# Short convolution of the SSM branch on four 64x64 tiles of the array, two channel tiles at a time

## The chip, the cores and the metric

The kernel runs on the 8 NeuronCores of one Trainium2 chip. Each core works on one prompt of 2048 tokens and on 16 sample tokens; the cores exchange nothing. The metric is the device time of the slowest core in microseconds, lower is better.

## The reference

One layer of a hybrid decoder. All mixers read one projection of the normalised input, `xn @ w_in`. The part that the change touches is the short causal convolution in front of the state-space scan:

```python
def causal_depthwise_conv(u, hist, w):
    width = w.shape[0]
    seq = u.shape[1]
    full = jnp.concatenate([hist.astype(u.dtype), u], axis=1)
    out = full[:, 0:seq] * w[0]
    for k in range(1, width):
        out = out + full[:, k:k + seq] * w[k]
    return out, full[:, seq:]
...
    xbc_c, ssm_conv_new = causal_depthwise_conv(xbc, ssm_hist, ssm_conv_w)
    xbc_c = jax.nn.silu(xbc_c + ssm_conv_b)
    xs, bm, cm = jnp.split(xbc_c, [SSM_D_INNER, SSM_D_INNER + SSM_GROUPS * SSM_STATE], axis=-1)
```

`xbc` has 3072 channels (2048 of x, 512 of B, 512 of C) and the width is 4. Another branch has a convolution of width 3; its matmuls are not changed. The rest of the layer (scan, gated branches, cross-attention, merge, SwiGLU) and the sample tokens' step keep their computation.

## The kernel before

The 2048 tokens are worked on in four token tiles of 512 (`t`). `program_order` writes out one list of steps, and every engine's program walks through that list and does its own part of each step; semaphores tie the parts together, and each engine takes its instructions in that order. So the list is the schedule. `tile_order(t)` (line 239) writes one token tile: first the projection-and-convolution stage, then the scan mixed with other projections (`scan_order`, line 171, which spreads the steps of `filler` between the scan's), then the output projections, the merge, and the feed-forward block.

The projection-and-convolution stage has 24 channel tiles of 128 channels (`c`; 0 to 15 are x, 16 to 19 B, 20 to 23 C). For each:

- `xb`: TensorE makes the projection with 8 matmuls of 512 columns into a PSUM bank (line 809, by `proj512`, line 750). ScalarE copies it to one of two buffers `xb`, behind three columns of history (line 1276). VectorE writes that history, makes four diagonal 128 x 128 weights `dg` from the four taps (line 1617, `diag`, line 1543) and keeps the last three columns for the next token tile (`histB`, line 1629).
- `cv`: TensorE does the convolution as four matmuls, each with one diagonal against the buffer shifted by one column, adding up in one bank (line 817, the matmul is line 824). ScalarE applies SiLU with the channel's bias from there (line 1286): x into one of two halves of `sCt`, B and C into `BT` and `CT`.
- `xT` (c below 20): TensorE transposes four blocks of 128 x 128 (line 834), and ScalarE or VectorE by turns copies them to `xs_v` (part of `HB`) or `Btok`.

In the list, step `xb` of c is followed by `cv` of c - 1 and `xT` of c - 2. Banks are taken in turn from a ring of 8 (7 in token tile 0) by `take`, which also makes TensorE wait until the bank's last reader is done. The scan begins with `CB` (line 853), the product of B and C, which waits for all 24 SiLUs.

Weights come in slabs of up to 1 MB into three slots `WR`: in token tile 0, and for some slabs later, as f32 from `wpk` by POOL's queue (converted on the way, line 1944), else as bf16 from the scratch `wsc` by SP's queue (line 2099). A slab is loaded into a slot when TensorE has finished the slab three before it. In token tile 0 the stage also holds the memory tokens' norm, keys and values; in tiles 2 and 3 its first steps also hold the state update of some sample tokens (lines 1155 and 1161) and the final norm of the tile before.

The convolution's lines on TensorE:

```python
bank = take(RT[t], step, (S("silu"), n + 1))
pe.wait_ge(S("xb_cp"), n + 1)
pe.wait_ge(S("dg"), n + 1)
for k in range(4):
    ins = pe.eng.matmul(bank[:, :], dg[n % 2][:, k, :], xb[n % 2][:, k:k + T], start=k == 0, stop=k == 3)
ins.then_inc(S("cv_mm"), 1)
```

## Time and profile before

| what | us |
|---|---|
| median of 3 runs (2017.71 to 2020.85) | 2019.64 |
| profiled execution: span of its slowest core, core 0 (no other time is recorded for it) | 2015.5 |
| profiled execution: spans of the 8 cores | 1989.5 to 2015.5 |
| TensorE busy on core 0 | 1845.1 |
| VectorE, ScalarE, GpSimd busy | 980.9, 904.9, 431.5 |
| the stage in token tiles 0, 1, 2, 3, from the span's start | 33 to 140, 573 to 641, 1053 to 1129, 1530 to 1605 |

All rows are of core 0. PE is TensorE's matmuls, PEld its weight loads, DVE VectorE, ACT ScalarE, POOL GpSimd. A matmul's duration runs from its start to the modelled end of its drain, so matmuls that follow each other closely overlap in the rows, and the distance between starts tells the pace. "Idle before" is the engine's idle time ahead of a group, with what ended it. The granted clock of TensorE is given as a share of full speed (1.00 is 2.4 GHz); over the span it was 0.981 on core 0.

### The profile page before, as it was taken

To read this page: it belongs to the slowest core of one execution; us is meant where nothing else is said; L and a number is where in the kernel's file an instruction comes from. 1 tells how busy PE (TensorE), PEld (TensorE's weight loads), DVE (VectorE), ACT (ScalarE), POOL (GpSimd) and SP (SyncE) were. 2 spreads that over 40 slices of the span, in tenths; PEclk is the share of its full clock that TensorE was granted. 3 is DMA by queue.
4 is the path that set the end of the run, shared out by engine and by line. 5 is a ranking of instruction groups with operands and counts; after the bars stand their busy time and mean duration, and the time that the engine had idled before them with its cause. 6 is when DMAs were issued, how large, how long until landed. Compare 5 with 4: busy or idle time off the path is not lost.

```text
span 2015.5 us, 36995 instructions; the slowest of 8 cores (1989.5 to 2015.5 us)
## 1 busy us (share of the span) xinstructions
PE 1845.1 (92%) x12040; PEld 934.0 (46%) x12258; DVE 980.9 (49%) x2204; ACT 904.9 (45%) x2046; POOL 431.5 (21%) x570
## 2 busy tenths in 40 slices
PE   4899989879899999988999999988999999999997
PEld 2544544344344554434444454434444445554553
DVE  4447786132134787433425488723434468742212
ACT  4455664023155665312517576512435567631311
POOL 0013442000001434103310243302321053310000
PEclk9999999999999999998999999999999999999999
DMA  8697779999979787987975455587985323256553
GB/s 199 123 186 152 139 137 187 191 226 191 188 200 211 184 186 171 242 202 194 262 206 190 118 143 141 147 220 180 250 225 193 140 100 111 106 158 148 156 123 101
DMA packets 63178, 348.97 MB, mean 173 GB/s; under 512 B 7136, under 2 KB 8800, under 8 KB 36864
## 3 DMA queue, kind: packets, MB, share of 16 engines
q0 software_dynamic: 27968, 161.30, 44.3%
q1 hardware_dynamic: 35024, 185.29, 26.7%
q8 instruction: 105, 1.72, 0.3%
q14 instruction: 81, 0.66, 0.1%
HBM read 405.18 MB, written 69.56 MB: 236 GB/s over the span
## 4 chain that ended last, share of the span: by engine, by line
PE 70%; DMA 14%; issue 5%; DVE 5%; ACT 4%; DVEq 0%; ACTq 0%; POOL 0%; SPq 0%; POOLq 0%
PE ps L750 34%; DMA WR<-wpk 9%; PE ps L1048 6%; PE ps L980 5%; PE ps L842 4%; PE ps L824 3%; PE ps L997 3%; DMA wsc<-WR 2%; DMA WR<-wsc 2%; PE ps L755 1%; PE ps L1009 1%; PE ps L869 1%; PE ps L867 1%; PE ps L920 1%; PE ps L834 1%
## 5 line engine op out<-in xcount | busy, mean ns | idle before, releaser
L750 PE MATMUL ps<-G,WR 128*128 128x512 bf16 (+1 forms) x4038 | 914.4, 374 | 64.2 <-DMA WR<-wpk 41.3
L750 PEld LDWEIGHTS ps<-G,WR 128*128 128x128 bf16 x4160 | 397.5, 99 | 469.1 <-issue 88.0
L1944 POOL DMA_DIRECT2D WR<-wpk x115 | 63.8, 554 | 861.4 <-PE ps L755 241.3
L1533 DVE SCALAR_TENSOR_TENSOR sA<-sA,ps 128x512 f32<-128x512 f32 x96 | 66.0, 687 | 242.8 <-PE ps L997 151.7
L1527 DVE TENSOR_TENSOR HB<-sA,ps 128x512 bf16<-128x512 f32 x88 | 60.3, 688 | 235.9 <-PE ps L750 173.8
L1333 ACT ACTIVATE Ltt<-ps,nbi 128x128 bf16<-128x128 f32 x512 | 146.6, 375 | 53.9 <-PE ps L869 53.4
L1048 PE MATMUL ps<-WR,HB 128*128 128x512 bf16 x688 | 156.1, 385 | 5.5 <-DMA WR<-wpk 4.5
L1442 ACT ACTIVATE sA<-ps 128x512 f32<-128x512 f32 x88 | 52.2, 597 | 169.0 <-PE ps L750 168.9
L980 PE MATMUL ps<-G,WR 128*128 128x512 bf16 x502 | 119.2, 379 | 5.6 <-DVE G L1767 4.6
L842 PE MATMUL ps<-WR,G 128*128 128x512 bf16 x495 | 116.0, 381 | 4.3 <-DVE PTt L1527 3.3
L997 PE MATMUL ps<-YN,WR 128*128 128x512 bf16 x502 | 117.7, 385 | 0.5
L1048 PEld LDWEIGHTS ps<-WR,HB 128*128 128x128 bf16 x704 | 68.7, 99 | 90.5 <-issue 12.6
L824 PE MATMUL ps<-xb,dg 128*128 128x512 bf16 x368 | 97.0, 381 | 2.9 <-DVE dg L1530 1.3
L1208 ACT ACTIVATE G<-ps 128x512 bf16<-128x512 f32 (+2 forms) x73 | 51.7, 728 | 104.4 <-PE ps L777 74.8
L1979 POOL TENSOR_TENSOR xddt<-HB,dsd 128x512 bf16<-128x512 bf16 x64 | 67.5, 1055 | 82.2 <-DVE Btok L1639 73.6
L1428 ACT ACTIVATE sA<-ps 128x512 f32<-128x512 f32 x64 | 38.2, 597 | 103.4 <-PE ps L750 77.3
L1208 ACT ACTIVATE xb<-ps 128x512 bf16<-128x512 f32 x96 | 57.7, 601 | 60.0 <-PE ps L750 59.7
L1527 DVE TENSOR_TENSOR X<-X,ps 128x512 f32<-128x512 f32 x32 | 21.9, 686 | 126.8 <-PE ps L1048 126.8
L1629 DVE COPY histB<-xb 128x3 bf16<-128x3 bf16 x96 | 19.8, 206 | 130.4 <-ACT xb L1208 128.8
L1435 ACT ACTIVATE sA<-ps 128x512 f32<-128x512 f32 x32 | 19.1, 596 | 140.1 <-PE ps L750 140.1
L1995 POOL TENSOR_TENSOR gst<-gst,eps 128x1 f32<-128x1 f32 x64 | 13.4, 209 | 315.1 <-ACT ynbt L1347 315.1
L997 PEld LDWEIGHTS ps<-YN,WR 128*128 128x128 bf16 x512 | 50.9, 99 | 63.5 <-issue 5.4
(258 smaller groups left out, 2807.1 us busy)
## 6 DMA issues: line engine op xcount, KB each, us to landing
WR<-wpk POOLq DMA_DIRECT2D x73, 1024.0 KB, 11.9
WR<-wsc SPq DMA_DIRECT2D x71, 1024.0 KB, 6.1
wsc<-WR SPq DMA_DIRECT2D x27, 1024.0 KB, 10.1
WR<-wpk POOLq DMA_DIRECT2D x32, 768.0 KB, 9.2
WR<-wsc SPq DMA_DIRECT2D x32, 768.0 KB, 5.2
G<-st_ssmT POOLq DMA_DIRECT2D x12, 1024.0 KB, 12.8
sssmT<-G POOLq DMA_DIRECT2D x12, 1024.0 KB, 9.2
wsc<-WR SPq DMA_DIRECT2D x12, 768.0 KB, 7.8
```

The source lines that it names most:

```text
L750: ins = pe.eng.matmul(bank[:, t0:t0 + cn], w3[:, k, c0:c0 + 128], G1[:, k, t0:t0 + cn], start=k == 0, stop=k == 7)
L824: ins = pe.eng.matmul(bank[:, :], dg[n % 2][:, k, :], xb[n % 2][:, k:k + T], start=k == 0, stop=k == 3)
L842: ins = pe.eng.matmul(bank[:, :], G1[:, k, j * 128:(j + 1) * 128], w3[:, k, :], start=k == 0, stop=k == 7)
L980: ins = pe.eng.matmul(bank[:, :], w3[:, k, :], src[:, k, :], start=k == 0, stop=k == 7)
L997: ins = pe.eng.matmul(bank[:, :], w3[:, k, :], YN[:, k, :], start=k == 0, stop=k == 15)
L1048: ins = pe.eng.matmul(banks[j][:, :], hT_v[:, k0 + k, j * 128:(j + 1) * 128], w3[:, k, :], start=k0 + k == 0, stop=k0 + k == 21)
L1208: return act.eng.activation(out=out, in_=in_, func=AF.Copy, scale=scale)
L1333: ins = act.eng.activation(out=Lt[n % 3][:, hh, :], in_=BANK[step][:, hh * 128:(hh + 1) * 128], func=AF.Exp, bias=nbi[:, h0 + hh:h0 + hh + 1])
L1527: return dve.eng.tensor_tensor(out=out, in0=in0, in1=in1, op=op)
L1533: return dve.eng.scalar_tensor_tensor(out=out, in0=in0, scalar=scalar, in1=in1, op0=op0, op1=op1)
L1944: eng.dma_start(out=WR[i % NSLOT][:, 0:n], in_=src).then_inc(loaded(i)[0], 16)
L1979: eng.tensor_tensor(out=xdd[n % 2].rearrange(h8, h=8), in0=xs_v[:, j, g * 512:(g + 1) * 512].rearrange(h8, h=8), in1=fap(dsd4[:, j, g * 8: ...
```

## The change

The convolution is done for two channel tiles together. Their 256 channels are four blocks of 64, and each block has its own 64 x 64 quarter of the array: the quarter of row half r and column half h takes rows r of channel tile h of the pair, with its own 64 x 64 diagonal and its own stream of 512 columns, and writes column half h of bank r. A pair has 16 matmuls of 64 x 512 instead of 8 of 128 x 512. Bank 0 then holds the lower halves of both channel tiles and bank 1 the upper ones. For x the transposed copies put the blocks back (`turned`); for B and C the weight columns are stored in a permuted order (`pair_blocks`), so that the result comes out in place.

The buffers `xb` become four (two of them are the buffers `ub` of the other convolution), the diagonals four of half the width; `dtx` shares the memory of `acs`. In the list `cv` comes for two channel tiles after the `xb` step of an even c, and `xT` follows three channel tiles behind. The first step of `filler`, a z projection, moves ahead of the first `CB`. The constants grow by 48 columns. In the sample's step five copies replace one.

```diff
-    out, done, at = [("CB", 0)], 0, 0
+    out, done, at = [fill[0][0], ("CB", 0)], fill[0][1], 1
...
-        if c >= 1:
-            o.append(("cv", t, c - 1))
-        if 2 <= c < 22:
-            o.append(("xT", t, c - 2))
+        if 3 <= c < 23:
+            o.append(("xT", t, c - 3))
+        if c >= 2 and c % 2 == 0:
+            o += [("cv", t, c - 2), ("cv", t, c - 1)]
...
-    o.append(("cv", t, 23))
+    o += [("cv", t, 22), ("cv", t, 23)]
...
-    cons_in = din("consts", [128, 272])
+    cons_in = din("consts", [128, 320])
...
-    ub = [sb("ub%d" % i, [128, 2 + T], BF16) for i in range(2)]
-    xb = [sb("xb%d" % i, [128, 3 + T], BF16) for i in range(2)]
-    dg = [sb("dg%d" % i, [128, 4, 128], BF16) for i in range(2)]
+    ub = [sb("ub%d" % i, [128, 3 + T], BF16) for i in range(2)]
+    xb = [sb("xb%d" % i, [128, 3 + T], BF16) for i in range(2)] + ub
+    dg = [sb("dg%d" % i, [128, 4, 64], BF16) for i in range(4)]
+    id64 = sb("id64", [128, 64], BF16)
...
+    dtx = acs[:, 0:128]
...
+    def turned(c, bank):
+
+        pT = bank[:].bitcast(BF16)[:, 0:512]
+        if c >= 16:
+            return Btok[:, :, c - 16, :], pT.rearrange("p (j c) -> p j c", j=4)
+        pair = xs_v[:, :, c // 2 * 256:c // 2 * 256 + 256].rearrange("p j (b r m) -> p j b r m", b=2, r=2)
+        return pair[:, :, :, c % 2, :], pT.rearrange("p (j b m) -> p j b m", j=4, b=2)
...
             elif kind == "cv":
                 _, t, c = step
+                if c % 2:
+                    continue
                 n = t * 24 + c
-                bank = take(RT[t], step, (S("silu"), n + 1))
-                pe.wait_ge(S("xb_cp"), n + 1)
-                pe.wait_ge(S("dg"), n + 1)
+                banks = [take(RT[t], ("cv", t, c + r), (S("silu"), n + r + 1)) for r in range(2)]
+                pe.wait_ge(S("xb_cp"), n + 2)
+                pe.wait_ge(S("dg"), n + 2)
                 for k in range(4):
-                    ins = pe.eng.matmul(bank[:, :], dg[n % 2][:, k, :], xb[n % 2][:, k:k + T], start=k == 0, stop=k == 3)
-                ins.then_inc(S("cv_mm"), 1)
+                    for r in range(2):
+                        rows = slice(64 * r, 64 * r + 64)
+                        for h in range(2):
+                            ins = pe.eng.matmul(banks[r][64 * h:64 * h + 64, :], dg[(n + h) % 4][rows, k, :], xb[(n + h) % 4][rows, k:k + T],
+                                                start=k == 0, stop=k == 3)
+                        if k == 3:
+                            ins.then_inc(S("cv_mm"), 1)
...
-                act.wait_ge(S("cv_mm"), n - 1)
-                act.wait_ge(S("hst"), n - 1)
-                copy(xb[n % 2][:, 3:3 + T], bank[:, :]).then_inc(S("xb_cp"), 1)
+                act.wait_ge(S("cv_mm"), n // 2 * 2 - 2)
+                act.wait_ge(S("hst"), n - 3)
+                act.wait_ge(S("a3_mm"), t * 8)
+                copy(xb[n % 4][:, 3:3 + T], bank[:, :]).then_inc(S("xb_cp"), 1)
...
-                dst = xs_v[:, :, c * 128:(c + 1) * 128] if c < 16 else Btok[:, :, c - 16, :]
-                copy(dst, BANK[step][:].bitcast(BF16)[:, 0:512].rearrange("p (j c) -> p j c", j=4)).then_inc(S("xT_a"), 1)
+                copy(*turned(c, BANK[step])).then_inc(S("xT_a"), 1)
...
+                dve.wait_ge(S("eac"), t)
                 tt(dtx[:].rearrange("p (j c) -> p j c", j=4), BANK[step][:, 0:128].rearrange("p (j c) -> p j c", j=4),
...
-                b = xb[n % 2]
-                dve.wait_ge(S("cv_mm"), n - 1)
-                dve.wait_ge(S("hst"), n - 1)
+                b = xb[n % 4]
+                dve.wait_ge(S("cv_mm"), n // 2 * 2 - 2)
+                dve.wait_ge(S("hst"), n - 3)
+                dve.wait_ge(S("a3_mm"), t * 8)
                 dve.eng.tensor_copy(b[:, 0:3], histB[:, c, :])
-                diag(dg[n % 2], cw[:, c, :], 4).then_inc(S("dg"), 1)
+                diag(dg[n % 4], cw[:, c, :] if c < 16 else cwx[:, c - 16, :], 4, id64[:]).then_inc(S("dg"), 1)
...
                 u = ub[n % 2]
+                dve.wait_ge(S("cv_mm"), (t + 1) * 24)
+                dve.wait_ge(S("hst"), (t + 1) * 24)
                 dve.wait_ge(S("a3_mm"), n - 1)
...
+def pair_blocks(a, axis):
+
+    shape = a.shape[:axis] + (-1, 2, 2, 64) + a.shape[axis + 1:]
+    return a.reshape(shape).swapaxes(axis + 1, axis + 2).reshape(a.shape)
...
+            if key[0] == "xb" and key[1] >= 4:
+                blk = pair_blocks(blk, 1)
```

On TensorE, in the middle of the stage of token tile 2 (x channels; L750 and L761 are the projection, L824 and L840 the convolution, L834 and L852 the transposes; ps are banks, G1 the normalised input, WR the slots), before:

```order
L750 MATMUL ps1<-G1,WR2 128x512 x8
L824 MATMUL ps2<-xb1,dg1 128x512 x4
L834 MATMUL ps3<-cstb,sCt 128x128 x4
L750 MATMUL ps4<-G1,WR2 128x512 x8
L824 MATMUL ps5<-xb0,dg0 128x512 x4
L834 MATMUL ps6<-cstb,sCt 128x128 x4
```

The same place in the changed kernel, up to the first round of the pair's second buffer set:

```order
L761 MATMUL ps3<-G1,WR2 128x512 x8
L852 MATMUL ps4<-cstb,sCt 128x128 x4
L761 MATMUL ps5<-G1,WR0 128x512 x8
L852 MATMUL ps6<-cstb,sCt 128x128 x4
L840 MATMUL ps7<-ub0,dg2 64x512
L840 MATMUL ps7<-ub1,dg3 64x512
L840 MATMUL ps0<-ub0,dg2 64x512
L840 MATMUL ps0<-ub1,dg3 64x512
```

Two projections and two transposes now stand between convolutions, and the convolution of a pair goes into two banks at once, three further rounds like the four rows at the end.

On TensorE at the end of the stage of token tile 1 (L842 and L860 are the z projection of the scan's filler, L858 and L876 the product `CB`, L867 and L885 the first matmul of the scan's mask), before:

```order
L750 MATMUL ps<-G,WR 128x512 x8
L824 MATMUL ps<-xb,dg 128x512 x8
L858 MATMUL ps<-CT,BT 128x128 x4
L842 MATMUL ps<-WR,G 128x512 x16
L867 MATMUL ps<-cstb 128x512
```

and in the changed kernel:

```order
L761 MATMUL ps<-G,WR 128x512 x8
L840 MATMUL ps<-ub,dg 64x512 x16
L860 MATMUL ps<-WR,G 128x512 x8
L876 MATMUL ps<-CT,BT 128x128 x4
L860 MATMUL ps<-WR,G 128x512 x8
L885 MATMUL ps<-cstb 128x512
```

Eight matmuls of the z projection moved ahead of the product.

On ScalarE at the same place (L1296 and L1315 are the SiLUs, L1208 and L1226 copies, L1313 and L1331 the tanh of the z projection into sA; MCt holds the copied product), before:

```order
L1208 ACTIVATE xb<-ps 128x512
L1296 ACTIVATE CT<-ps,cons 128x512
L1208 ACTIVATE xb<-ps 128x512
L1296 ACTIVATE CT<-ps,cons 128x512 x2
L1208 ACTIVATE MCt<-ps 128x512
L1313 ACTIVATE sA<-ps 128x512 x2
```

and in the changed kernel:

```order
L1226 ACTIVATE ub<-ps 128x512
L1315 ACTIVATE CT<-ps,cons 128x512 x2
L1226 ACTIVATE ub<-ps 128x512
L1315 ACTIVATE CT<-ps,cons 128x512 x2
L1331 ACTIVATE sA<-ps 128x512
L1226 ACTIVATE MCt<-ps 128x512
L1331 ACTIVATE sA<-ps 128x512
```

The SiLUs come in twos, and one tanh moved ahead of the product's copy.

## Rows read from the trace of the kernel before

**Rows 1.** The page: busy time by engine, and the chain by engine.

```profile
PE 1845.1 (92%) x12040; PEld 934.0 (46%) x12258; DVE 980.9 (49%) x2204; ACT 904.9 (45%) x2046; POOL 431.5 (21%) x570
...
PE 70%; DMA 14%; issue 5%; DVE 5%; ACT 4%; DVEq 0%; ACTq 0%; POOL 0%; SPq 0%; POOLq 0%
```

**Rows 2.** Windows of the stage, core 0: length, busy us by engine, clock, DMA.

```profile
core 0: us, PE busy (x) PEld busy (x) DVE busy (x) ACT busy (x) POOL busy (x), PEclk, DMA share, GB/s
...
86.00:112.00 26.00, 24.86 (x173) 13.87 (x174) 10.23 (x50) 9.20 (x15) 2.12 (x4) 1.00 0.95 175
112.00:140.00 28.00, 26.72 (x199) 13.77 (x201) 9.73 (x48) 14.30 (x24) 2.10 (x3) 1.00 0.94 184
...
606.00:641.00 35.00, 34.65 (x191) 16.96 (x194) 16.29 (x82) 18.89 (x31) 3.75 (x6) 1.00 0.94 211
1052.00:1087.00 35.00, 32.09 (x206) 14.79 (x209) 21.20 (x88) 29.45 (x45) 1.14 (x2) 1.00 0.45 165
```

**Rows 3.** Timeline of TensorE in tile 1: start, length, line, shape, count.

```profile
608.74 1.03 PE L824 MATMUL ps<-xb,dg 128*128 128x512 bf16 x4
609.61 0.39 PE L834 MATMUL ps<-cstb,sCt 128*128 128x128 bf16 x4
...
611.56 1.03 PE L824 MATMUL ps<-xb,dg 128*128 128x512 bf16 x4
...
612.64 1.89 PE L750 MATMUL ps<-G,WR 128*128 128x512 bf16 x8
614.37 1.03 PE L824 MATMUL ps<-xb,dg 128*128 128x512 bf16 x4
```

**Rows 4.** Groups over the span: count, busy us, mean ns, idle before.

```profile
L824 PE MATMUL ps<-xb,dg 128*128 128x512 bf16 x368 | 97.0, 381 | 2.9 <-DVE dg L1530 1.3 <-issue 0.9
...
L1296 ACT ACTIVATE sCt<-ps,cons 128x512 bf16<-128x512 f32 x64 | 44.1, 689 | 15.6 <-PE ps L824 14.8 <-PE ps L834 0.5
...
L824 PEld LDWEIGHTS ps<-xb,dg 128*128 128x128 bf16 x384 | 35.9, 98 | 45.6 <-issue 7.2
...
L834 PE MATMUL ps<-cstb,sCt 128*128 128x128 bf16 x256 | 25.0, 221 | 6.0 <-ACT sCt L1296 6.0
...
L1208 ACT ACTIVATE HB<-ps 128x512 bf16<-128x512 bf16 x32 | 19.1, 595 | 0.0
...
L1296 ACT ACT_TABLE_LOAD x9 | 11.5, 1283 | 2.3 <-PE ps L824 2.2
...
L858 PE MATMUL ps<-CT,BT 128*128 128x128 bf16 x64 | 6.2, 219 | 3.8 <-ACT CT L1296 3.8
```

**Rows 5.** Timeline of TensorE round a matmul on 32 rows, tile 1.

```profile
957.27 1.89 PE L750 MATMUL ps<-G,WR 128*128 128x512 bf16 x8
959.09 0.39 PE L1155 MATMUL ps<-BT,E 32*128 32x512 bf16 x1
959.41 1.47 PE L750 MATMUL ps<-G,WR 128*128 128x512 bf16 x6
```

**Rows 6.** Timeline of TensorE: matmuls on 16 columns, tile 0.

```profile
44.16 0.36 PE L1068 MATMUL ps<-dtw,SG 128*16 128x32 bf16 x8
```

**Rows 7.** Timeline of TensorE: f32 matmuls on 16 rows, tile 0.

```profile
70.82 2.86 PE L1075 MATMUL ps<-X 16*128 16x32 f32 x24
```

**Rows 8.** Waits in tile 0's stage: us in total, times, longest.

```profile
PE ps L777 <- DVE Ltt L1533: 3.6, 1, 3.6
...
PE ps L750 <- DMA WR<-wpk: 1.0, 1, 1.0
```

**Rows 9.** Timeline of TensorE at the end of tile 1's stage.

```profile
639.48 2.19 PE L824 MATMUL ps<-xb,dg 128*128 128x512 bf16 x8
642.60 0.38 PE L858 MATMUL ps<-CT,BT 128*128 128x128 bf16 x4 [0.93 <-ACT CT L1296]
```

**Rows 10.** Groups of TensorE in tile 1's stage: the projection.

```profile
L750 PE MATMUL ps<-G,WR 128*128 128x512 bf16 x186 | 44.4, 379 | 0.3
```

More of the change, by code:

```diff
@@ L509, in build @@
     dtw = sb("dtw", [128, 8, 32], BF16)
-    cons = sb("cons", [128, 272])
+    cons = sb("cons", [128, 320])
     scw = cons[:, 0:24].rearrange("p (c k) -> p c k", k=3)
@@ L516, in build @@
     Dc = cons[:, 256:272]
+    cwx = cons[:, 272:304].rearrange("p (c k) -> p c k", k=4)
+    cbx = cons[:, 304:320]
     SG1 = sb("SG1", [128, 8, NSB], BF16)
@@ L553, in build @@
     Sbf = sb("Sbf", [128, 2048], BF16)
-    dtx = sb("dtx", [128, 128])
     dtn = sb("dtn", [128, 128])
@@ L1295, in act_program @@
                 dst = sC[n % 2] if c < 16 else BT[:, c - 16, :] if c < 20 else CT[:, c - 20, :]
-                act.eng.activation(out=dst, in_=BANK[step][:, :], func=AF.Silu, bias=cb[:, c:c + 1]).then_inc(S("silu"), 1)
+                act.eng.activation(out=dst, in_=BANK[step][:, :], func=AF.Silu, bias=(cbx if c < 16 else cb)[:, c:c + 1]).then_inc(S("silu"), 1)
             elif kind == "xT":
@@ L1474, in act_program @@
                 act.wait_ge(S("nxm"), 2)
-                milestone(copy(xraw, BANK[("s_xb",)][:, 0:384]))
+                raw = BANK[("s_xb",)][:, 0:384].rearrange("p (c t) -> p c t", t=16)
+                own = xraw.rearrange("p (c t) -> p c t", t=16)
+                copy(own[:, 0:16, :], raw[:, 0:16, :])
+                lo, hi = slice(0, 64), slice(64, 128)
+                ev, od = slice(16, 24, 2), slice(17, 24, 2)
+                copy(own[lo, ev, :], raw[lo, ev, :])
+                copy(own[hi, od, :], raw[hi, od, :])
+                copy(own[hi, ev, :], raw[lo, od, :])
+                milestone(copy(own[lo, od, :], raw[hi, ev, :]))
             elif kind == "s_z":
@@ L1541, in milestone, with diag @@
             ins.then_inc(S("s_dve"), 1)
-        def diag(dst, w, n):
+        def diag(dst, w, n, one=ident_b):
             for k in range(n):
-                ins = ts(dst[:, k, :], ident_b, w[:, k:k + 1], ALU.mult)
+                ins = ts(dst[:, k, :], one, w[:, k:k + 1], ALU.mult)
             return ins
@@ L1571, in dve_program @@
         chain(ts(abc[:], abc[:], -1.0, ALU.mult))
+        chain(tt(id64[:], ident_b[:, 0:64], ident_b[:, 64:128], ALU.add))
         tt(E32[:], ident_b[0:32, 0:NSB], ident_b[0:32, NSB:2 * NSB], ALU.add).then_inc(S("E32"), 1)
@@ L1637, in dve_program @@
                     dve.wait_ge(S("s_ymm"), 8 * (t - 1))
-                dst = xs_v[:, :, c * 128:(c + 1) * 128] if c < 16 else Btok[:, :, c - 16, :]
-                dve.eng.tensor_copy(dst, BANK[step][:].bitcast(BF16)[:, 0:512].rearrange("p (j c) -> p j c", j=4)).then_inc(S("xT_d"), 1)
+                dve.eng.tensor_copy(*turned(c, BANK[step])).then_inc(S("xT_d"), 1)
             elif kind == "acs":
@@ L2262, in _consts @@
     return c
+def pair_blocks(a, axis):
+    shape = a.shape[:axis] + (-1, 2, 2, 64) + a.shape[axis + 1:]
+    return a.reshape(shape).swapaxes(axis + 1, axis + 2).reshape(a.shape)
 def unpack(r):
+    pcs = r["pssmc"].transpose(1, 0, 2).reshape(3072, 3)
+    pcs = np.concatenate([pcs[:2048], pair_blocks(pcs[2048:], 0)], 0)
     u = r["sconv1"].reshape(128, 8, 16).transpose(2, 1, 0).reshape(NSB, 1, D)
@@ L2269, in unpack @@
     return (r["y_prompt"], r["y_sample"], r["pmk"].reshape(256, 4, 256), r["pmv"].reshape(256, 4, 256),
-            r["pconv"].transpose(2, 1, 0).reshape(2, 1024), r["pssmc"].transpose(2, 1, 0).reshape(3, 3072),
+            r["pconv"].transpose(2, 1, 0).reshape(2, 1024), pcs.T,
             r["pssmT"].reshape(128, 32, 64).transpose(1, 2, 0),
@@ L2289 @@
     Dc = np.repeat(f(inp["ssm_d"][0]), 64).reshape(16, 128).T
-    cons = np.ascontiguousarray(np.concatenate([v.reshape(128, -1) for v in (scw_c, cw_c, cb_c, nw_c, hp_bc, Dc)], 1))
+    cwx = np.ascontiguousarray(pair_blocks(f(inp["ssm_conv_w"][0])[:, 2048:], 1).reshape(4, 8, 128).transpose(2, 1, 0))
+    cbx = np.ascontiguousarray(pair_blocks(f(inp["ssm_conv_b"][0])[:2048], 0).reshape(16, 128).T)
+    cons = np.ascontiguousarray(np.concatenate([v.reshape(128, -1) for v in (scw_c, cw_c, cb_c, nw_c, hp_bc, Dc, cwx, cbx)], 1))
     wpk = np.empty((WTOT,), np.float32)
-    for off, n, parts in PLAN.values():
+    for key, (off, n, parts) in PLAN.items():
         dst = wpk[off:off + 128 * n].reshape(128, n)
```

## The prediction

> **What bounds the kernel now.** I read the page first, then the projection-and-convolution stage of each of the four token tiles in windows, then that stage row by row, and last the rows that resemble what the change adds. TensorE is busy 92% of the span and makes up 70% of the chain that ended last; DMA is 14% of that chain [rows 1]. "Busy" hides the idle here, as a matmul's 0.379 us includes its drain. So the reader should look at starts. In the steady part of the stage [rows 3] the groups of one channel tile follow each other every 2.82 us (608.74, 611.56, 614.37): eight projection matmuls, four convolution matmuls, four transposes. Eight matmuls take 1.89 us from first start to last end, so one starts every (1.89 - 0.38)/7 = 0.215 us, four transposes come (0.39 - 0.22)/3 = 0.057 apart [rows 3, 4], and 12 x 0.215 + 4 x 0.057 = 2.81 fills the period. Weight loads (0.098 us) lie entirely under the matmuls [rows 4]. There TensorE is the bound without a gap, while ScalarE is busy 18.9 us of 35 and VectorE 16.3 [rows 2]. It is different in three places: the second half of the stage in token tile 0, where DMA is busy 95% and 94%; the start of tile 0, where TensorE waits 3.6 us for a normalised row [rows 8]; and the first half in tile 2, where ScalarE is busy 29.4 us of 35 [rows 2] (tile 3 runs the same steps).
>
> **The main part: the convolution's matmuls.** Before, a pair of channel tiles has 8 matmuls, 8 x 0.215 = 1.72 us; there are 384, hence 48 pairs [rows 4]. After, a pair has 16 matmuls with 64 x 64 weights, in four rounds of four, each matmul on its own quarter of the array, and the array is divided before them and joined after them.
>
> The division: a matmul on 32 rows between full ones [rows 5] starts at 959.09, while the last full one before it started at 957.27 + 1.89 - 0.38 = 958.78, so 0.31 instead of 0.215; the way back is 959.41 - 959.09 = 0.32. Each switch costs 0.10 us, two per pair.
>
> The rounds: no row of before runs two matmuls on the array at once, so I bound it. At best a matmul of a round starts as soon as the one ahead of it has issued: on 16 columns, load and matmul go by in (0.36 - 0.18)/7 = 0.025 us [rows 6]. The streams of one quarter are still 0.215 apart, so the last of 16 starts 3 x 0.215 + 3 x 0.027 = 0.73 us after the first, and the pair costs 0.10 + 0.73 + 0.31 = 1.14 us. Weight loads on 16 rows of 128 columns in f32 pace their matmuls at (2.86 - 0.27)/23 = 0.113 us [rows 7]. By columns, 64 of them are half of that, 0.056 (an estimate). Then 15 x 0.057 + 0.41 = 1.27 us. I take the middle, 1.20 us: 0.52 us less per pair (0.45 to 0.58), 25.0 us over 48 pairs. At the worst, no two run together: 16 x 0.215 + 0.20 = 3.64 us, 1.92 us more per pair.
>
> The Trainium skill (TensorEngine Tiling (Array Packing), "Restrictions") says that column tiling disables the fast weight load, and its page TensorE: Matmul & The Clock Gate ("LDWEIGHTS (loading the stationary operand)") prices a load at columns / 1.2 GHz, 53 ns for 64 columns; by that estimate a pair would cost 15 x 0.055 + 0.41 = 1.24 us and the sum below would be about 2 us smaller.
>
> **What of it doesn't reach the end.** In tile 0, the three pairs ahead of that wait [rows 8] only lengthen it: -1.6 us. From 86 to 140 us, DMA at 0.945 leaves at most 5.5% of 54 us, 3.0 us, of the 3.6 that seven pairs offer, and TensorE already waits 1.0 us for a weight slab there [rows 2, 8]; I take half, 1.5, so -2.1. In tiles 2 and 3 the first four or five pairs (2.3 us) meet ScalarE with 5 us of room, part of it waits between dependent steps; -1.5 each. Together -6.7. The later waits for weight slabs neither grow nor shrink: a slab is asked for only when the third before it has been used up, so requests and uses move together.
>
> **The moved steps.** After the last convolution TensorE waits for the last SiLU before the first B-C product: 642.60 against 639.48 + 2.19 - 0.38 + 0.215 = 641.51, so 1.1 us [rows 9], and the product waits so in all four tiles (3.8 us by the profile, which leaves out each drain [rows 4]). After the change eight z matmuls stand in between (8 x 0.215 = 1.72, with the switch 2.03). The last convolution matmul started at 641.29, so the product came 1.31 later; the SiLUs of the last pair now follow each other, which makes that 1.31 + 0.69 = 2.0 us: just hidden, +4.4 us. Behind it on ScalarE a tanh now precedes the copy of the B-C product; the mask products that need that copy come two places later, so I count nothing. Transposes waited 6.0 us in all for a SiLU [rows 4]; now they stand one projection (1.72 us) behind the pair. The SiLU's 0.69 fits, a table load of 1.28 in front of it doesn't [rows 4], so I count half, +3.0. The one wait of 1.3 us for a diagonal [rows 4] goes, as four sets of buffers replace two: +1.3.
>
> **Costed at nothing.** The diagonals become half as wide, which shortens work on VectorE; it is idle for more than half of the steady stretch [rows 2], and if that cover were gone the change would gain there, not lose. The unmixing copies move the same 512 elements in shorter runs (0.60 us on ScalarE [rows 4], and as many on VectorE); twice that would add 8 x 0.60 = 4.8 us per tile to ScalarE, hidden in the second halves and partly not in the first ones of tiles 2 and 3, perhaps 2 us each: that is in the range. Four more small copies run in tile 0 on a ScalarE that is busy 14.3 us of 28 [rows 2]. The added waits (on the previous tile's short convolution and decay; on this tile's convolutions ahead of the shared buffers) are for work that ends tens of microseconds earlier. The added 24 KB of constants ride in the first load.
>
> **Sum.** -25.0 + 6.7 - 4.4 - 3.0 - 1.3 = -27.0 us. The profiled execution's slowest core spans 2015.5 us, 4.1 below the median of 2019.64, which I take as the launch around it. 2019.6 - 27.0 = 1992.6 us.
>
> **The rivals.**
> (a) The saved TensorE time is eaten by its feeders. For it: DMA at 94% in the second half of tile 1 too, and ScalarE's first halves [rows 2]. Then only the second halves of tiles 1 to 3 gain, 21 pairs x 0.52 = 10.9, plus 4.4: 2004 us. Against it: the projections of tile 1's stage wait 0.3 us in all [rows 10], and its period is exactly TensorE's [rows 3]. 9%.
> (b) Slower: the two column halves of a row half take turns, in their streams or their loads, so two matmuls of four run at once. Each round is then 2 x 0.215 (0.54 with both loads exposed), a pair 1.9 to 2.4 us, say 2.15: +0.43 x 48 = 20.6, less the 8.7 of the moved steps: 2031 us. It decides from a round of 0.33 us on, where a pair costs 1.72. For it: no row of before shows two streams through the same rows. Against it: loads of full-array weights hide under a matmul that uses the same rows [rows 3, 4]. 8%.
> The Trainium skill (TensorE: Matmul & The Clock Gate, "The mechanism") says that a weight load overlaps a running matmul only when the row group differs, which speaks for (b), as the second matmul of each round shares the row group of the first; the 0.098 us loads under a gapless 0.215 us pitch disagree with that rule on the full array.
> (c) Slower: 64 columns load as slowly as the 0.113 us of rows 7: 15 x 0.113 + 0.41 = 2.11 us, +18.7 - 8.7: 2030 us. It decides from 0.087 us per load on. 3%.
> (d) The change doesn't do what it says, and the quarters run one after another: +1.92 x 48 - 8.7 = +83.5: 2103 us. 7%.
> The same page ("Measured speedup vs the span model") reports 6.32 times for nine tiles in rows and columns at once, which speaks against (b) and (d).
>
> **How the numbers follow.** The forecast has 73%. Its own range: 0.58 per pair and little lost, -36, 1984; 0.45 per pair, slower unmixing copies and half of the moved steps' gain, -16, 2003. With rival (a) that is 82%, so the range goes to 2008 and down to 1983. Two runs of this kernel can be told apart from about 0.2% on, 4 us. Faster: forecast and (a), 0.82. Within: the lower end of (b), 0.04. Slower: the rest of (b), (c) and (d), 0.14.
>
> **What would show it.** Right: convolution matmuls in groups of 16 whose 64 x 512 starts lie some 0.03 to 0.06 us apart, with the first matmul after them 1.1 to 1.3 us after the last full one; a period of 5.1 us per pair instead of 5.63 in the second halves of tiles 1 to 3; no idle before the B-C product. Wrong: starts 0.1 us apart or more; a new TensorE wait for a slab, a copy or a SiLU in the stage; the time won back before the end in a longer wait for slabs.

## The result, and the profile after

The changed kernel takes 2002.1 us in the median of its runs against 2020.2 us of the kernel before beside it; the ratio is 0.9898, 95% interval [0.9867, 0.9928], so about 20 us less. Some executions fall into a slower state, in which one die of the chip has a lower clock; the ratios and the single times below leave them out, the two medians here hold one each. The experiments ran the same kernel again on two chips: 0.9863 [0.9824, 0.9901] and 0.9842 [0.9798, 0.9886], 28 and 32 us less. The forecast was 27.0 us less. The profiled execution took 2003.4 us; core 0, its slowest, spans 2001.8 us (2015.5 before).

The page of the changed kernel, busy time and the chain that ended last, beside [rows 1]:

```profile
PE 1837.9 (92%) x12642; PEld 917.6 (46%) x12642; DVE 977.6 (49%) x2205; ACT 901.5 (45%) x2050; POOL 428.8 (21%) x570
...
PE 70%; DMA 15%; DVE 5%; issue 5%; ACT 4%; DVEq 0%; POOL 0%; ACTq 0%; SPq 0%; POOLq 0%
```

The page hardly moves, as 768 matmuls on quarters, 0.4 us each with their drain, stand for 384 on the full array. The starts tell more. TensorE of the changed kernel in the steady part of tile 1 (start, length, line, shape, count), beside [rows 3]:

```profile
612.46 1.89 PE L761 MATMUL ps<-G,WR 128*128 128x512 bf16 x8
614.18 0.39 PE L852 MATMUL ps<-cstb,sCt 128*128 128x128 bf16 x4
614.50 1.06 PE L840 MATMUL ps<-xb,dg 64*64 64x512 bf16 x16
615.49 1.90 PE L761 MATMUL ps<-G,WR 128*128 128x512 bf16 x8
...
619.50 1.06 PE L840 MATMUL ps<-ub,dg 64*64 64x512 bf16 x16
...
624.49 1.06 PE L840 MATMUL ps<-xb,dg 64*64 64x512 bf16 x16
```

Sixteen matmuls of a pair (buffers xb and ub take turns) pass in 1.06 us with the drain, and a pair comes every 5.00 us (614.50, 619.50, 624.49); before it was two groups of [rows 3], 5.63 us. That is 0.63 us less per pair, with no gap between the groups. In detail: the last of the four transposes starts at 614.18 + 0.39 - 0.22 = 614.35 and the first convolution 0.15 later instead of 0.057 (the switch, 0.10); the last of the 16 starts 0.684 us after the first (records below), at 615.18, and the next projection 0.31 after that (0.215 and the switch back). Together 1.09 us, where the prediction had 1.20.

The start times of the 16 matmuls of one pair, in ns, from their single records (the changed kernel in the run "again", and the experiment "serial", both described below; core 3 of each):

```
changed, 600.63 us   0    3    7   10 | 240  243  247  250 | 457  460  463  467 | 674  677  681  684
serial,  606.03 us   0   13   27   40 | 240  253  267  280 | 457  470  484  497 | 674  687  702  714
```

Four matmuls start 3 to 4 ns apart, and the next four when the quarters have streamed their 512 columns. By the program, of such a four two and two use the same rows. The loads for the second round start 27 to 37 ns after the first matmul, while the first round still streams.

The groups over the span (count, busy us, mean ns of one, idle before), beside [rows 4]:

```profile
L840 PE MATMUL ps<-xb,dg 64*64 64x512 bf16 x384 | 26.9, 400 | 0.8 <-ACT xb L1226 0.5 <-issue 0.2
L840 PE MATMUL ps<-ub,dg 64*64 64x512 bf16 x384 | 26.3, 392 | 4.5 <-ACT ub L1226 3.3 <-DVE dg L1556 1.2
...
L852 PE MATMUL ps<-cstb,sCt 128*128 128x128 bf16 x256 | 25.3, 222 | 3.5 <-ACT sCt L1315 3.4
...
L1226 ACT ACTIVATE HB<-ps 128x512 bf16<-128x512 bf16 x32 | 19.1, 596 | 4.7 <-PE ps L852 4.7
...
L840 PEld LDWEIGHTS ps<-xb,dg 64*64 64x64 bf16 x384 | 9.7, 110 | 9.4 <-issue 3.5
...
L876 PE MATMUL ps<-CT,BT 128*128 128x128 bf16 x64 | 6.2, 219 | 0.0
```

The B-C product (L876) waits for nothing now, 3.8 us before. The transposes' wait for a SiLU fell from 6.0 to 3.4 us. New is the wait of the convolution for the copy of the projection, 3.3 + 0.5 us, and the wait for a diagonal, 1.2 us in all against 1.3 before, has moved: before it was one wait ahead of the last convolution of tile 2, now it is 0.64 and 0.55 us early in tiles 2 and 3 (below, the one before and the first of the two after). The unmixing copies cost what the plain ones did, 596 ns against 595. A load of 64 columns takes 110 ns in the mean and lies under the matmuls.

```profile
1126.73 1.03 PE L824 MATMUL ps<-xb,dg 128*128 128x512 bf16 x4 [1.32 <-DVE dg L1530]
```

```profile
1081.86 1.06 PE L840 MATMUL ps<-ub,dg 64*64 64x512 bf16 x16 [0.64 <-DVE dg L1556]
```

Where the new wait is, TensorE at the end of tile 1's stage shows, beside [rows 9]:

```profile
645.47 1.90 PE L761 MATMUL ps<-G,WR 128*128 128x512 bf16 x8
648.37 1.06 PE L840 MATMUL ps<-ub,dg 64*64 64x512 bf16 x16 [1.01 <-ACT ub L1226]
649.37 1.90 PE L860 MATMUL ps<-WR,G 128*128 128x512 bf16 x8
651.10 0.39 PE L876 MATMUL ps<-CT,BT 128*128 128x128 bf16 x4
```

The last pair needs the copy of the projection that has just ended, and nothing stands between (1.2 us by the starts; the profile's 1.0 leaves out the drain); so in tiles 1, 2 and 3, not in tile 0, where the sample's projections stand there. Behind it z fills the time until the SiLUs are done.

The windows beside [rows 2] (length, busy us by engine, clock, DMA share; the last two are the last 35 us of tile 1's stage and the first 35 of tile 2's):

```profile
86.00:112.00 26.00, 23.48 (x197) 12.66 (x195) 9.36 (x50) 8.92 (x16) 1.59 (x3) 0.93 1.00 180
112.00:140.00 28.00, 27.59 (x258) 13.90 (x251) 9.92 (x52) 15.80 (x30) 1.06 (x2) 1.00 0.96 189
...
614.00:649.00 35.00, 33.99 (x282) 16.17 (x284) 17.44 (x90) 20.18 (x34) 3.69 (x6) 1.00 0.88 212
1052.00:1087.00 35.00, 32.00 (x267) 14.15 (x264) 21.03 (x88) 28.55 (x44) 1.13 (x2) 0.95 0.42 145
```

Tile 0 is different. Its waits from 28 to 137 us, beside [rows 8], and TensorE round the first of them and at 73 us:

```profile
PE ps L788 <- DVE Ltt L1559: 4.4, 1, 4.4
PE ps L761 <- DMA WR<-wpk: 2.5, 1, 2.5
```

```profile
51.08 1.01 PE L788 MATMUL ps<-cstb,Ltt 128*128 128x128 bf16 x8 [4.44 <-DVE Ltt L1559]
...
54.17 1.92 PE L840 MATMUL ps<-xb,dg 64*64 64x512 bf16 x16
...
67.72 4.95 PE L1093 MATMUL ps<-X 16*128 16x32 f32 x32
...
73.14 1.92 PE L840 MATMUL ps<-ub,dg 64*64 64x512 bf16 x16
```

The wait for the norm grew from 3.6 to 4.4 us, that for a slab from 1.0 to 2.5, and two pairs take 1.92 us instead of 1.06: their rounds are 0.43 us apart, and the granted clock is 0.50 there, 1.2 GHz instead of 2.4. One comes behind the wait, the other behind 5 us of f32 matmuls on 16 rows.

### The profile page after: what moved, and what is told of

It is laid out like the page before. It is cut to its first block, busy times and chain, and to the rows that moved or that the text cites. A ratio compares the mean times of both kernels' runs of the same rounds, so it can differ in the third digit from the quotient of the medians.

```text
span 2001.8 us, 37874 instructions; the slowest of 8 cores (1961.4 to 2001.8 us)
## 1 busy us (share of the span) xinstructions
PE 1837.9 (92%) x12642; PEld 917.6 (46%) x12642; DVE 977.6 (49%) x2205; ACT 901.5 (45%) x2050; POOL 428.8 (21%) x570
## 4 chain that ended last, share of the span: by engine, by line
PE 70%; DMA 15%; DVE 5%; issue 5%; ACT 4%; DVEq 0%; POOL 0%; ACTq 0%; SPq 0%; POOLq 0%
PE ps L761 35%; DMA WR<-wpk 9%; PE ps L1066 6%; PE ps L998 5%; PE ps L860 4%; PE ps L1015 3%; DMA wsc<-WR 3%; DMA WR<-wsc 2%; PE ps L840 2%; PE ps L766 2%; PE ps L885 1%; PE ps L887 1%; PE ps L1027 1%; PE ps L938 1%; PE ps L852 1%
## 5 line engine op out<-in xcount | busy, mean ns | idle before, releaser
L761 PE MATMUL ps<-G,WR 128*128 128x512 bf16 (+1 forms) x4160 | 936.2, 375 | 60.8 <-DMA WR<-wpk 49.5
L761 PEld LDWEIGHTS ps<-G,WR 128*128 128x128 bf16 x4160 | 394.9, 99 | 495.4 <-issue 116.5
L860 PE MATMUL ps<-WR,G 128*128 128x512 bf16 x512 | 120.3, 383 | 5.3 <-DVE HB L1559 3.2
L1226 ACT ACTIVATE G<-ps 128x512 bf16<-128x512 f32 (+2 forms) x73 | 51.7, 728 | 110.3 <-PE ps L788 80.5
L2019 POOL TENSOR_TENSOR Sf<-Sf,eac 128x512 f32<-128x512 f32 x64 | 69.5, 1087 | 37.0 <-ACT Sbf L1226 35.1
L1553 DVE TENSOR_TENSOR MCt<-Ltt,MCt 128x512 bf16<-128x512 bf16 x128 | 73.6, 575 | 7.6 <-ACT Ltt L1351 7.5
L998 PEld LDWEIGHTS ps<-G,WR 128*128 128x128 bf16 x512 | 48.6, 98 | 61.6 <-issue 7.1
```

The source lines that it names most:

```text
L761: ins = pe.eng.matmul(bank[:, t0:t0 + cn], w3[:, k, c0:c0 + 128], G1[:, k, t0:t0 + cn], start=k == 0, stop=k == 7)
L860: ins = pe.eng.matmul(bank[:, :], G1[:, k, j * 128:(j + 1) * 128], w3[:, k, :], start=k == 0, stop=k == 7)
L998: ins = pe.eng.matmul(bank[:, :], w3[:, k, :], src[:, k, :], start=k == 0, stop=k == 7)
L1553: return dve.eng.tensor_tensor(out=out, in0=in0, in1=in1, op=op)
L2019: eng.tensor_tensor(out=sv, in0=sv, in1=fap(eac4[:, 1, j, g * 8:g * 8 + 1], [[1, 8], [0, 64]]), op=ALU.mult).then_inc(S("Sdec"), 1)
```

## The experiments

Three chips (A, B, C) were used; kernels are compared with the kernel before on their own chip. Lengths of stages are medians over the eight cores of one profiled execution each, in us. "Stage" runs from the first step-size matmul of a token tile to the start of its last convolution matmul, "scan" from there to the start of the last product of the scan, so that it holds the moved z block in both orders.

```
                chip  ratio to before [95%]     stage: tile 0    1     2     3    scan: tile 0    1      2      3
before_trace    C     -                               110.1  70.1  76.6  76.1        193.1  180.4  177.5  175.8
after_trace     C     0.9842 [0.9798, 0.9886]         108.8  63.8  69.9  70.3        191.8  179.6  176.8  174.7
norm_late       C     0.9890 [0.9845, 0.9935]         108.0  63.8  70.6  70.3        190.8  180.2  176.3  174.7
norm_late20     C     0.9886 [0.9831, 0.9942]         107.3  62.8  68.8  69.2        190.4  180.3  176.2  174.6
again           A     0.9863 [0.9824, 0.9901]         106.0  63.8  70.6  70.3        191.9  180.3  176.3  174.6
serial          A     one run, 1983.2 us              106.2  64.1  70.2  70.6        192.1  181.5  176.4  174.7
paired_full     A     1.0012 [0.9978, 1.0045]         110.9  70.8  76.5  76.3        191.2  179.3  176.1  174.2
cb_first        A     0.9910 [0.9877, 0.9943]         105.9  63.8  70.6  70.8        194.3  181.8  179.6  176.5
extra_t0        B     0.9916 [0.9886, 0.9947]         112.3  63.8  70.3  70.3        192.1  180.6  176.5  174.6
extra_t123      B     0.9978 [0.9953, 1.0002]         105.2  70.4  75.8  75.5        192.3  180.2  176.4  174.7
one_tap_t0      B     0.9845 [0.9817, 0.9872]         103.4  63.8  69.9  70.3        191.8  180.1  176.3  174.7
late20          B     0.9874 [0.9845, 0.9903]         106.6  62.8  68.8  69.2        191.7  180.8  176.3  174.6
```

The lengths of tiles 1 to 3 repeat to within 0.7 us from chip to chip, those of tile 0 to within 3.

**again.** The changed kernel as it is.

> The changed kernel as it is, for comparison with the runs beside it. Its first runs gave 2002 us against 2020 us of the kernel before (ratio 0.990). Both theories expect 0.987 to 0.993 again; in the trace a pair of channel tiles that costs 1.09 us from the last full matmul ahead of it to the first behind it, less 0.215.

Measured: 0.9863, just below the range that was expected (the interval reaches to 0.9901), and the pair as in the first profile.

**serial.** The order of the sixteen matmuls:

```diff
-                for k in range(4):
-                    for r in range(2):
-                        rows = slice(64 * r, 64 * r + 64)
-                        for h in range(2):
+                for r in range(2):
+                    rows = slice(64 * r, 64 * r + 64)
+                    for h in range(2):
+                        for k in range(4):
...
-                        if k == 3:
-                            ins.then_inc(S("cv_mm"), 1)
+                    ins.then_inc(S("cv_mm"), 1)
```

> The same sixteen matmuls per pair, but each quarter's four taps one after another. Theory (the gain comes from four streams at a time, and TensorE starts its matmuls in program order): the taps of one quarter start 0.215 us apart and only the hand-over to the next quarter is free, so the last of 16 starts 4 x 0.645 = 2.58 us after the first, a pair costs 2.58 + 0.41 = 3.0 us instead of 1.1, and the time grows by 36 x 1.9 = 68 us in tiles 1 to 3 and by up to 23 us in tile 0: 2065 to 2095 us. Rival 1 (narrower weights or the halved rows make each stream shorter, the order does not matter): 2002 us. Rival 2 (no overlap between the quarters at all in this order): 16 x 0.215 + 0.2 = 3.64 us per pair, 2100 to 2125 us.

TensorE in tile 1, experiment "serial":

```profile
601.49 1.09 PE L840 MATMUL ps<-xb,dg 64*64 64x512 bf16 x16
602.51 1.90 PE L761 MATMUL ps<-G,WR 128*128 128x512 bf16 x8
```

The theory fell. One run took 1983 us, the stages are those of "again" within 0.4 us, and the sixteen matmuls take 1.09 us instead of 1.06. The start times above show why: there are four rounds of four again, 13 ns apart within a round. The matmuls that raise the convolution's semaphore are the eighth and sixteenth in the program; by start they are the 14th and 16th of their pair (0.687 and 0.714 us after the first). So the quarters do not wait for each other's taps in program order. Rival 1 gave the right time for another reason: the streams of one quarter are as long as ever, 0.217 us apart. The Trainium skill (TensorE: Matmul & The Clock Gate, "The mechanism") says that matmuls start and end strictly in program order; by that rule this run would have needed 3.0 us per pair (the estimate of the expectation above), and the measurement decides otherwise. Whether the reordering is done by the array or by the step that turns the program into instructions, the records don't tell.

**paired_full.** The moved steps without the tiling; two sets of diagonals instead of four, with plain column order everywhere:

```diff
-                    for r in range(2):
-                        rows = slice(64 * r, 64 * r + 64)
-                        for h in range(2):
-                            ins = pe.eng.matmul(banks[r][64 * h:64 * h + 64, :], dg[(n + h) % 4][rows, k, :], xb[(n + h) % 4][rows, k:k + T],
-                                                start=k == 0, stop=k == 3)
+                for r in range(2):
+                    for k in range(4):
+                        ins = pe.eng.matmul(banks[r][:, :], dg[(n + r) % 2][:, k, :], xb[(n + r) % 4][:, k:k + T], start=k == 0, stop=k == 3)
...
-                diag(dg[n % 4], cw[:, c, :] if c < 16 else cwx[:, c - 16, :], 4, id64[:]).then_inc(S("dg"), 1)
+                dve.wait_ge(S("cv_mm"), n // 2 * 2)
+                diag(dg[n % 2], cw[:, c, :] if c < 16 else cwx[:, c - 16, :], 4).then_inc(S("dg"), 1)
```

> The moved steps alone: two channel tiles convolved back to back on the full array with 128 x 128 diagonals (two sets of diagonals instead of four, as four do not fit in memory), plain column order everywhere. Theory 1 (the prediction's terms: the wait of the B-C product 4.4, half of the transposes' waits 3.0): 7 us less than before, 2012 to 2013 us. Theory 2 (read from the trace after: the B-C product no longer waits, but the last pair now waits 1.2 us for the copy of the last projection in tiles 1 to 3, and the transposes' waits stay at 4 us): 0 to 3 us less than before, 2017 to 2020 us. Rival (the moved steps are the whole gain): 2002 us.

The convolution's groups of "paired_full", and its last pair in tile 1:

```profile
L837 PE MATMUL ps<-xb,dg 128*128 128x512 bf16 x192 | 47.4, 391 | 0.3 <-ACT xb L1221 0.3
L837 PE MATMUL ps<-ub,dg 128*128 128x512 bf16 x192 | 47.1, 389 | 5.2 <-DVE dg L1543 5.0 <-ACT ub L1221 0.2
...
635.68 1.89 PE L837 MATMUL ps<-ub,dg 128*128 128x512 bf16 x8 [1.60 <-DVE dg L1543]
```

Measured: 1.0012 [0.9978, 1.0045]. The rival (2002 us, a ratio of 0.99) is out, and so is theory 1, whose 7 us less are a ratio of 0.9965; theory 2 stands: the moved steps alone change the time by nothing that can be told, within 7 us. The two sets of diagonals cost hardly anything beyond that: 4.6 of their 5.0 us of waiting stand ahead of the last pair of tiles 1 to 3 (1.5 to 1.6 us each), where the changed kernel waits 1.0 us each for the copy instead, and the convolution's idle time is 0.3 + 5.2 us here and 0.8 + 4.5 in the changed kernel. So from "paired_full" to "again", on one chip and in one order, it is the quarters that are compared: the stages lose 4.9, 7.0, 5.9 and 6.0 us, 23.8 of the 48 x 0.63 = 30 us that the quarters take off TensorE, and the two ratios differ by 0.0149, 30 us with an uncertainty of 10.

**cb_first.** The product ahead of z again:

```diff
-    out, done, at = [fill[0][0], ("CB", 0)], fill[0][1], 1
+    out, done, at = [("CB", 0)], 0, 0
```

> The changed kernel with the B-C product ahead of the first z block again. Theory 1 (z hides the wait for the last SiLU, 2.0 us now that two SiLUs follow the last pair): 4 x 2.0 = 8 us more than the changed kernel, 2010 us. Theory 2 (the ScalarE chain behind the last pair, SiLU, SiLU, copy of the product, sets the start of the scan, and z in front only fills the wait): 0 to 3 us more, 2002 to 2005 us.

The end of tile 1's stage in "cb_first":

```profile
624.86 1.06 PE L840 MATMUL ps<-ub,dg 64*64 64x512 bf16 x16 [1.04 <-ACT ub L1226]
627.53 0.58 PE L876 MATMUL ps<-CT,BT 128*128 128x128 bf16 x4 [1.61 <-ACT CT L1315]
```

Theory 1 holds by the trace: the product starts 627.53 - 624.86 - 0.68 = 1.99 us after the last convolution, just as with z in between, so z costs nothing there. The scans grow by 2.4, 1.5, 3.3 and 1.9 us, 9.1 in all, against 8 expected; the ratios differ by 0.0047, 9 us, with intervals that overlap.

**extra_t0, extra_t123, one_tap_t0.** TensorE time added or taken away, by stage. The first two repeat three rounds (in the second with the condition "t > 0"), the third leaves out three of the four taps:

```diff
-                for k in range(4):
+                for i, k in enumerate((0, 1, 2, 0, 1, 2, 3) if t == 0 else range(4)):
...
-                                                start=k == 0, stop=k == 3)
+                                                start=k == 0, stop=k == 3 or t == 0 and i == 2)
```

```diff
-                for k in range(4):
+                for k in (3,) if t == 0 else range(4):
...
-                                                start=k == 0, stop=k == 3)
+                                                start=t == 0 or k == 0, stop=k == 3)
```

> In token tile 0 alone three more rounds of four matmuls per pair (taps 0 to 2 are done once more, the sum then started afresh), 3 x 0.215 = 0.645 us of TensorE per pair, 7.7 us over 12 pairs: what the tiling took off there is given back. Theory (tile 0 is set by what arrives, the norms at its start and the weight slabs' DMA behind, so TensorE time saved there was worth nothing): 0 to 2 us more than the changed kernel. Rival (TensorE sets tile 0 too, and the missing gain went elsewhere): 7.7 us more.

> The same three rounds more, but in token tiles 1 to 3: 36 x 0.645 = 23.2 us of TensorE. Theory (TensorE bounds the stage there, each microsecond counts): 18 to 23 us more than the changed kernel, 2020 to 2025 us, about the kernel before. Rival (feeders bound it, and the saved time is partly slack): under 10 us more.

> In token tile 0 alone only one of the four taps is computed (its values are left incomplete there): 0.645 us less TensorE per pair, 7.7 us over 12 pairs. Theory (tile 0 waits for norms and weight slabs): 0 to 2 us less than the changed kernel. Rival (TensorE sets it): 7.7 us less, 1994 us.

In tiles 1 to 3 (against the two other kernels' 63.8, 70.1 and 70.3) the stages grow by 6.6, 5.7 and 5.2 us: 17.5 of the 23.2 added. The time returns to 0.9978 of before, 16 to 27 us more than the changed kernel's three ratios. TensorE bounds these stages; a quarter of what was added only fills waits that were there.

In tile 0 the theory fell on one side. Of 7.7 us added the stage takes 5.7 (106.6 in "late20", whose tile 0 is unchanged, to 112.3); of 7.7 us taken away it gives back 3.2. Tile 0's waits in "one_tap_t0", core 0:

```profile
PE ps L761 <- DMA WR<-wpk: 4.5, 1, 4.5
PE ps L788 <- DVE Ltt L1559: 4.4, 1, 4.4
```

Over the eight cores the slab waits of tile 0's stage are 4.6 us in the mean here, 2.3 in "late20" and 1.1 in "extra_t0"; the wait for the norm is the same in all three. So of the 4.5 us that "one_tap_t0" does not give back the slabs hold 2.3. The granted clock, mean of the cores, is lower too, 0.88 against 0.90 in "late20" from 28 to 86 us and 0.93 against 0.99 from 86 to 112. Time that is added counts for three quarters, time that is taken away for two fifths, by the stage. The two ratios, 0.9916 and 0.9845, differ by 14 us with an uncertainty of 8, so they can't tell this from the whole 15.4.

**late20.** In tiles 1 to 3 a pair of convolutions between the last projection and the last pair:

```diff
-        if c >= 2 and c % 2 == 0:
+        if c >= 2 and c % 2 == 0 and (t == 0 or c < 22):
             o += [("cv", t, c - 2), ("cv", t, c - 1)]
+        if t and c == 23:
+            o += [("cv", t, 20), ("cv", t, 21)]
```

> In token tiles 1 to 3 the pair of channel tiles 20 and 21 is convolved behind the projection of tile 23 instead of ahead of it, so that the last pair no longer waits for the copy of that projection. Theory 1 (this wait, 1.2 us in each of three tiles, is on the path): 3 to 4 us less than the changed kernel, with no gap before the last pair. Theory 2 (the four SiLUs then follow each other behind the last pair, 4 x 0.69 = 2.8 us, and the B-C product waits instead): no difference, with a wait of about 1 us ahead of the product.

The end of tile 1's stage in "late20", core 0:

```profile
614.79 1.06 PE L842 MATMUL ps<-xb,dg 64*64 64x512 bf16 x16
616.02 1.06 PE L842 MATMUL ps<-ub,dg 64*64 64x512 bf16 x16 [0.17 <-DVE dg L1558]
617.01 1.90 PE L862 MATMUL ps<-WR,G 128*128 128x512 bf16 x8
618.75 0.39 PE L878 MATMUL ps<-CT,BT 128*128 128x128 bf16 x4
```

The wait of 1.2 us is gone, 0.17 for a diagonal is left, and the product waits for nothing. The stages are 1.0, 1.3 and 1.1 us shorter, 3.4 in all, as theory 1 has it; "norm_late20" shows the same on another chip. The time, 0.9874, can't be told from that of the changed kernel, which was not run on this chip (0.9842 to 0.9898 on the others).

**before_trace, after_trace, norm_late, norm_late20.** Both kernels and two variants on one chip. The edit of "norm_late" (the fourth kernel has that of "late20" too):

```diff
-        if t == 0 and c == 6:
+        if t == 0 and c == 7:
             o += norm_turn("mem", 0, range(2))
```

> The kernel before, profiled on the same chip as the three kernels beside it, so that its stages can be set against theirs. Expected: a clock of 0.93 to 0.98 from 28 to 58 us, stages (first step-size matmul to last convolution) of about 107 to 110, 70, 76 and 76 us as the median of the cores.

> The changed kernel, on the same chip. Expected: a ratio of 0.985 to 0.990; stages in tiles 1 to 3 that are 5 to 6.5 us shorter than before on this chip, in tile 0 by 1 to 4 us; a clock of 0.89 to 0.91 from 28 to 58 us, as the wait for the memory rows' norm (4.4 us here, 3.6 before) has one convolved channel tile less ahead of it.

> The changed kernel with, in token tile 0, the transposes of the memory rows' norm behind the projection of channel tile 7 instead of tile 6: a projection, a pair of convolutions and four transposes (1.72 + 1.09 + 0.25 = 3.1 us) then run ahead of the wait for that norm. Theory 1 (this wait and the lower clock behind it are where tile 0 lost its gain): the wait falls from 4.4 to under 2 us, the clock from 28 to 58 us rises to 0.93 or more, and 2 to 4 us of the time go. Theory 2 (tile 0 is set by the weight slabs' DMA behind that, which takes back what is won): the wait falls, the slab waits from 86 to 136 us grow by as much, and the stage of tile 0 stays within 1 us.

> Both edits together: the memory rows' norm one projection later in tile 0, and the pair of channel tiles 20 and 21 behind the projection of tile 23 in tiles 1 to 3. Theory 1 of both: 1 us off the stage of each of tiles 1 to 3, 2 to 4 us off that of tile 0, 5 to 7 us less than the changed kernel, about 0.983 of the kernel before. Theory 2 of both: no difference that the runs can tell.

TensorE at the norm of the memory rows, before and after, core 3 of "before_trace" and of "after_trace":

```profile
50.02 1.89 PE L750 MATMUL ps<-G,WR 128*128 128x512 bf16 x8
55.48 0.61 PE L777 MATMUL ps<-cstb,Ltt 128*128 128x128 bf16 x8 [3.57 <-DVE Ltt L1533]
```

```profile
46.73 1.89 PE L761 MATMUL ps<-G,WR 128*128 128x512 bf16 x8
53.06 1.01 PE L788 MATMUL ps<-cstb,Ltt 128*128 128x128 bf16 x8 [4.45 <-DVE Ltt L1559]
```

The same wait in "paired_full", core 0:

```profile
53.57 1.01 PE L787 MATMUL ps<-cstb,Ltt 128*128 128x128 bf16 x8 [4.43 <-DVE Ltt L1546]
```

On this chip the stages lose 1.3, 6.3, 6.7 and 5.8 us (20.1) and the scans 1.3, 0.8, 0.7 and 1.1 (3.9). TensorE comes to the norm 3.3 us sooner, the norm itself 2.4 us; the order contributes, as four channel tiles instead of five are convolved ahead of it; "paired_full", in the same order on the full array, has the same wait of 4.4 us. The granted clock, mean of the cores, falls from 0.951 to 0.890 between 28 and 58 us and from 0.929 to 0.889 between 58 and 86 us: 30 x 0.061 + 28 x 0.040 = 2.9 us of full clock. Ratio, clock and tile 0 are near what was expected, tile 2's 6.7 us a little above.

The waits of "norm_late" in tile 0, core 0:

```profile
PE ps L761 <- DMA WR<-wpk: 3.8, 2, 2.7
PE ps L797 <- DVE G L1622: 2.0, 1, 2.0
PE ps L788 <- DVE Ltt L1559: 1.4, 1, 1.4
```

The wait for the norm falls to 1.4 us and the clock from 28 to 58 us rises to 0.954, as theory 1 has it. But 2.0 us of the wait come back at the next step, the memory projection (L797), for the copy of those transposes, and the clock is 0.853 from 58 to 86 us instead of 0.889. The stage is 0.8 us shorter, which theory 2 said, though not by its slabs. Neither variant is shown to be faster than the changed kernel: both ratios are 0.989, with intervals that overlap the changed kernel's, so by the time it is theory 2 of "norm_late20" that stands. In "norm_late20" the clock of cores 0 and 1 was 0.74 and 0.75 from 58 to 86 us and 0.81 up to 136; why, no run tells.

## Why the prediction came out as it did

- **The pair was mis-sized: 0.63 us less, not 0.52.** The division costs 0.10 us each way, as taken from [rows 5]. The rounds were bounded from [rows 6] and [rows 7] by 0.73 and 0.86 us from first to last start; they take 0.68, below the lower end, since the matmuls of a round start 3 to 4 ns apart, not 25 or 57. Over 48 pairs 30 us, not 25.
- **The price of a load did not set the pace.** The Trainium skill (TensorEngine Tiling (Array Packing), "Restrictions") says that column tiling disables the fast weight load. A load of 64 columns does take 110 ns, more than the 98 of 128 columns before [rows 4], but all of it is hidden, so the estimate of 1.24 us per pair does not apply (the sum takes 55 ns per load; with the 53 quoted beside it, it is 1.21).
- **Rival (b).** The Trainium skill (TensorE: Matmul & The Clock Gate, "The mechanism") says that a load overlaps a running matmul only when the row group differs. That does not hold here: quarters on the same rows start 3 to 4 ns apart, and the loads of a round run while the round ahead streams through the same rows. Rival (d) went the same way, more thoroughly than foreseen: even taps in an unfavourable order run together.
- **Tile 0: a gain of 2.5 us expected, 1.3 found** on the chip with both traces (4.9 from "paired_full" to "again" on another). Of 12 x 0.63 = 7.6 us offered, 6.3 are missing. As an estimate, the longer wait for the norm takes 0.9 of it, the slabs 2.1 (3.3 against 1.2 us, mean of the cores) and the clock up to 2.9. The first two were named, at 1.6 and 2.1; the clock was not foreseen. The wait was also put down to the wrong thing: the prediction has three pairs ahead of it whose saved time only lengthens it, but two pairs stand there, and "paired_full", which saves nothing, waits as long. Its clock is 0.91 from 28 to 58 and from 58 to 86 us (0.951 and 0.929 before, on another chip), so that by this estimate the moved steps bring the wait and more than half of the clock's fall, a cost that the prediction did not give them.
- **Tiles 2 and 3 were to lose 1.5 us each to ScalarE, tile 1 nothing.** Of 7.6 us offered per tile, 1.3, 0.9 and 1.8 are missing in tiles 1, 2 and 3. In "norm_late20" on the same chip, where the last pair does not wait for its copy, 0.3 and 0.7 are missing in tiles 1 and 3 and none in tile 2. So the loss is that wait for the most part, and ScalarE's first halves cost little.
- **The moved steps.** The B-C product's wait: 4.4 expected, the scans lost 3.9, with the mechanism shown by "cb_first". The transposes: 6.0 fell to 3.4 us, 2.6 of 3.0 expected. The step that failed is the one not there: the last pair waits for its copy, 1.2 us in three tiles ("late20" takes off 3.4 us by removing it). The diagonal's wait of 1.3 us went from where it was, with this wait in its place, but 1.2 us came up early in tiles 2 and 3. The prediction listed the added waits and left out that the pair needs a younger copy than the single tile did. By these terms the moved steps bring 3.9 + 2.6 + 0.1 - 3.8 = 2.8 us instead of 8.7, and "paired_full", with its 2 us more than before and an uncertainty of 7, agrees with that and not with 8.7.
- **Costed at nothing, and so it was:** the unmixing copies (596 against 595 ns).

The sum, on the chip with both traces: the pairs offer 30.2 us; tile 0 keeps back 7.6 - 1.3 = 6.3; in tiles 1 to 3, 22.7 are offered and 18.8 arrive, so 3.9 are lost there (0.7 in "norm_late20", without the last pair's wait); the product's wait brings 3.9. 30.2 - 6.3 - 3.9 + 3.9 = 23.9 us, what stages and scans show, and the span of the eight cores, in the mean, is 24.1 us shorter: outside of stages and scans it is 934.9 us before and 935.2 after. That this is near the 27.0 of the forecast owes something to luck: a pair taken too dear (5.2 us) and moved steps taken too good (5.9) offset each other. What the runs show beside it, 20 to 32 us by chip, with intervals of 6 to 9 us either way, is compatible with 23.9. The time outside of stages and scans, with the same steps in all kernels, differs from one profiled execution to the next, from 931 to 947 us in the mean of the cores, and TensorE's slab waits in it from 45 to 58; the prediction took these waits to stay as they are, and no experiment was made on them.

## What to carry to other kernels

Price a divided array by the streams of one quarter plus two switches, here 4 x 0.215 + 0.20 us and 0.03 for the starts within the rounds, 1.09 in all; the loads and the order of the quarters did not matter. When steps are paired, ask which younger input the last pair needs, and leave one independent step between them. A stage that stands near what arrives, like tile 0, gives back only part of what an engine saves, and a longer wait went with a lower TensorE clock behind it (4.4 us instead of 3.6, and 0.890 instead of 0.951): look at stage lengths and at the granted clock by window, not at the busy shares.
